# GpSimd makes the lower halves of the first expert weight slot; VectorE makes those of the second inside the expert stage

## The edit

GpSimd, behind its clearing work in the router, makes the lower halves of slot A of group 0 (two operations of 128 x 1024), as soon as ScalarE has made the upper halves. VectorE no longer makes lower halves in the router. It makes those of slot B of group 0 inside the expert stage, behind the two `xlo` of expert 0 (in the dense program ahead of slot A of group 1), and waits there first for GpSimd's two marks, so that the count of finished halves stays in order.

```diff
@@ Router.pool
         pool.memset(self.c.slot_tokens, 0.0).then_inc(self.cleared.sem, self.cleared.mark(self.layer))
         pool.wait_ge(self.cleared.sem, self.cleared.at(self.layer))
+        self.experts.lower_ahead(pool, 0)
@@ Router.vector
         dve.tensor_copy(c.table[:, 32:48], c.ps[:, 2, 32:48]).then_inc(self.vector_done, self.dve.mark("table"))
-        for p in range(2):
-            self.experts.lower_ahead(dve, p)
@@ FeedForward.vector
+        dve.wait_ge(c.lo_done, self.L0 + 2)
+        lower("B", 0)
         lower("A", 1)
```

## The program it belongs to

```python
def moe(h, w_router, b_router, w_gate, w_up, w_down):
    logits = jnp.einsum('...d,de->...e', h, w_router).astype(jnp.float32)
    scores = jax.nn.sigmoid(logits)
    ...
    gates = jnp.sum(jax.nn.one_hot(idx, N_EXPERTS, dtype=jnp.float32) * wts[..., None], axis=-2)
    g = jnp.einsum('...d,edf->...ef', h, w_gate)
    u = jnp.einsum('...d,edf->...ef', h, w_up)
    a = jax.nn.silu(g) * u * gates[..., None].astype(h.dtype)
    return jnp.einsum('...ef,efd->...d', a, w_down)
```

## Where the time went without the edit

| what | value |
| --- | --- |
| time, median of 3 runs | 2828.93 us (2825.93 to 2835.91) |
| the profiled execution's own time | 2832.11 us |
| its span | 2830.3 us |
| TensorE matmul, busy | 2646.9 us (94%) |
| VectorE, busy | 1959.4 us (69%) |
| ScalarE, busy | 1501.3 us (53%) |
| GpSimd, busy | 142.6 us (5%) |
| share of TensorE in the chain that ended last | 78% |

### One profiled run, no edit

The page is one execution under the profiler, slowest core; times in us unless marked ns, Lnnn a source line. Parts: engine busy times, 40 slices in busy tenths (PEclk is TensorE's granted clock), DMA queues, the critical chain, the costliest instruction groups (busy, mean ns, idle before and its releaser), DMA issues.

```text
span 2830.3 us, 52319 instructions
## 1 busy us (share of the span) xinstructions
PE 2646.9 (94%) x19702; PEld 2341.3 (83%) x19702; DVE 1959.4 (69%) x3468; ACT 1501.3 (53%) x2541; POOL 142.6 (5%) x174
## 2 busy tenths in 40 slices
PE   7988899997987999899899988999988899998999
PEld 5845578885776888698799988999988799997999
DVE  3167489997357999764677865678856667766677
ACT  3256378885256888654534465334732433455433
POOL 0000011100001110100000020000010000000000
PEclk9999999998998999899999999999989999999999
DMA  8371489996417999743255533555520255541553
GB/s 321 103 284 61 147 295 382 374 373 242 149 60 253 361 363 368 245 135 105 75 174 170 162 105 114 170 178 164 184 90 1 83 171 178 159 139 61 179 179 119
DMA packets 286582, 528.85 MB, mean 187 GB/s; under 512 B 14336, under 2 KB 207152, under 8 KB 285888
## 3 DMA queue, kind: packets, MB, share of 16 engines
q1 hardware_dynamic: 275472, 506.06, 51.7%
q0 software_dynamic: 9216, 12.61, 1.4%
q10 hardware_dynamic: 1712, 7.69, 0.7%
HBM read 526.21 MB, written 21.06 MB: 193 GB/s over the span
## 4 chain that ended last, share of the span: by engine, by line
PE 78%; DVE 6%; ACT 5%; issue 3%; DMA 1%; PEldq 0%; DVEq 0%; SPq 0%; ACTq 0%; PEld 0%; POOLq 0%
PE ps L2492 17%; PE ps L3073 6%; PE ps L3074 6%; PE ps L3075 6%; PE ps L2101 4%; PE ps L2103 4%; PE ps L2102 4%; PE ps L3093 3%; PE ps L3095 3%; PE ps L3094 3%; PE ps L2137 2%; PE ps L2138 2%; PE ps L2139 2%; PE ps L616 2%; PE ps L1013 1%
## 5 line engine op out<-in xcount | busy, mean ns | idle before, releaser
L2492 PE MATMUL ps<-H_part,W_hi 128*128 128x272 f32 (+2 forms) x2112 | 470.7, 303 | 22.3 <-DVE room_part L2930 9.7
L2297 DVE TENSOR_TENSOR W_lo<-ring,W_hi 128x1024 fp32r<-128x1024 f32 x376 | 443.5, 1221 | 31.3 <-ACT W_hi L2219 30.3
L3122 ACT ACTIVATE W_hi<-ring 128x1024 fp32r<-128x1024 f32 x264 | 263.1, 1049 | 294.4 <-PE ps L3095 186.0
L3073 PE MATMUL ps<-room_part,W_hi 128*128 128x272 f32 (+1 forms) x1408 | 404.6, 287 | 5.0 <-DVE room_part L2395 5.0
L3074 PE MATMUL ps<-room_part,W_hi 128*128 128x272 f32 (+1 forms) x1408 | 403.5, 287 | 0.0
L3075 PE MATMUL ps<-room_part,W_lo 128*128 128x272 f32 (+1 forms) x1408 | 402.8, 286 | 0.0
L2219 ACT ACTIVATE W_hi<-ring 128x1024 fp32r<-128x1024 f32 x376 | 376.6, 1052 | 35.0 <-PE ps L2103 12.7
L2492 PEld LDWEIGHTS ps<-H_part,W_hi 128*128 128x128 f32 x2112 | 352.0, 192 | 40.3 <-issue 26.7
L2492 PE MATMUL ps<-H_part,W_lo 128*128 128x272 f32 (+2 forms) x1216 | 359.2, 295 | 0.0
L3162 DVE TENSOR_TENSOR W_lo<-ring,W_hi 128x1024 fp32r<-128x1024 f32 x264 | 314.1, 1219 | 10.3 <-ACT W_hi L3122 9.4
L2465 DVE TENSOR_TENSOR W_lo<-ring,W_hi 128x1024 fp32r<-128x1024 f32 x186 | 224.4, 1245 | 118.6 <-ACT W_hi L2457 118.0
(11 more groups left out here) (553 smaller groups left out, 5257.2 us busy)
## 6 DMA issues: line engine op xcount, KB each, us to landing
ring<-in_w_expert SPq DMA_DIRECT2D x128, 1024.0 KB, 7.4
ring<-in_w_down SPq DMA_DIRECT2D x108, 1024.0 KB, 5.7
ring<-in_w_gate_up SPq DMA_DIRECT2D x88, 1024.0 KB, 5.1
ring<-in_w_mod SPq DMA_DIRECT2D x42, 1024.0 KB, 5.0
ring<-in_fox_w_in SPq DMA_DIRECT2D x32, 1024.0 KB, 5.8
ring<-in_gdn_w_in SPq DMA_DIRECT2D x16, 1024.0 KB, 5.9
ring<-in_gla_w_in SPq DMA_DIRECT2D x12, 1024.0 KB, 5.3
ring<-in_w_in_even SPq DMA_DIRECT2D x9, 1024.0 KB, 14.4
```

Source lines behind the costliest of these rows:

```text
L2297: dve.tensor_tensor(lo, c.ring[:, (self.g0 + p) % SLOTS, W], hi.bitcast(F32), ALU.subtract)\
L2492: mm = pe.matmul(self.out(i), a, b, start=(k == 0 and n_part == 0), stop=(k == KC - 1 and n_part == 2))
L3073: pe.matmul(out, wh[:, k, M], hi, start=(k == 0), stop=False)
```

## A guess before measuring

TensorE, busy 99.8 of 100 us inside the expert stage, passes entry shifts through to the end nearly whole. 2828.9 - 2.6 (second layer's entry) + 0.2 (cost) = 2826.5 us, range 2821 to 2833 us.

## Measured

About level: a run takes 0.19% more time than it did.

| | before | after |
| --- | --- | --- |
| time, median of 20 runs each | 2829.49 us (2822.95 to 2835.91) | 2835.29 us (2829.93 to 2839.59) |
| ratio of the runs, 95% interval | | 1.0019 [1.0013, 1.0026] |
| span of the profiled execution | 2830.3 us | 2832.3 us |

The kernel became slower by 0.19%, which is 5.4 us (3.7 to 7.4 us by the interval). The forecast was 2826.5 us with a range of 2821 to 2833 us. The change stays within 0.3%, as the forecast gave it an 88% chance to do, but it goes the other way and ends above the range. The two profiled executions differ by only 2.0 us. Each is one execution, and executions of one kernel differ by up to 13 us, so the spans don't carry the comparison. What can be compared is the stretch in which the change acts, measured in each trace from the same event to the same event.

A forecast was written before the change was run, and what follows sets the result against it.

The forecast's parts named there:

- the term for GpSimd: Router: GpSimd's two operations take about 5 us, end near 355.3 us before the fetch at 357.15; cost about 0, at most 0.5 us.
- the strongest way to the other side: GpSimd's traffic slows VectorE's routing chain, or its 3 us halves delay the fetch; 3 us lost per layer, about 2832 us.
- The entry to the second layer's expert stage: Without 4.62 us of lower halves, VectorE's entry ends about 875.0 us; first split starts about 876.9, not 879.56: 2.6 us gained.
- no gain: First layer's expert stage: VectorE already waits 3.38 us for its first token split, so its earlier entry gives nothing.
- whatever comes before: Second layer: VectorE's entry to the expert stage itself costs 5.77 us of "issue", regardless of the work ahead of it.
- Slot B's halves: Expert stage: slot B's lower halves, half of 4.62 us, follow the split and end before TensorE finishes slot A; cost about 0.

## Review

### Why the prediction was wrong

**Main cause.** The kernel got slower because GpSimd's two subtractions of 128x1024 hold up VectorE's chain of small routing operations, which ends in the route table that everything in the expert stage waits for. Two operations in each layer, which take about 0.2 us, were each held up by 2.1 to 2.2 us, nearly as long as one GpSimd subtraction takes (2.32 us). The table came 4.33 us later after ScalarE's first upper half in the first layer and 4.12 us in the second. Two such subtractions put alone into the kernel before, with nothing moved, gave 2836.5 us (1.0023 [1.0014, 1.0032]) where the change gave 2835.3 us (1.0019 [1.0013, 1.0026]). The change without GpSimd's part gave 2829.0 us (0.9998 [0.9989, 1.0007]).

**What blocks what.** It isn't GpSimd's being busy: five memsets at the same place left VectorE's operations with two SBUF inputs at 0.2 us each. Of the operations beside them they lengthened only the comparisons of an SBUF tensor with a column, from 1.65 to 3.88 us for eight; reductions with one SBUF input stayed at 0.2 us. And an operation with one of its inputs in PSUM wasn't lengthened by a GpSimd subtraction: the token split beside it took 0.69 us. The Trainium skill, "SBUF — State Buffer", section "Who interferes with whom", has this as a rule: VectorE and GpSimd share one pair of SBUF interfaces; a VectorE operation with two SBUF inputs contends with a GpSimd one that reads SBUF, not with one that only writes. The runs here agree with both parts (held up by 2.1 to 2.2 us beside subtractions, 0.2 us in all beside memsets). The same section says that VectorE's two-port modes contend with GpSimd. That would account for the comparisons held up by memsets, but in which mode they ran no run here shows.

**The step that failed.** It was the term for GpSimd: two operations of 2.45 us, done ahead of the fetch, "cost about 0, at most 0.5 us". Their duration was nearly right (2.32 us each), and they didn't hold back the fetch: GpSimd had been idle for 6.27 and 6.20 us when it began its first fetch. But the term asked only when GpSimd is done, not what its work does to the engine whose chain runs meanwhile. The prediction did name the right danger, as the strongest way to the other side, and priced it at 3 us a layer (about 2832 us in all) without working it out. It is 4.1 to 4.3 us a layer for the chain alone, and it came in every layer of both kernels that have such subtractions ahead of the table. The trace before held the evidence: next to a GpSimd operation on SBUF, VectorE's two subtractions took 4.14 us where they take 2.4 us alone.

**What was right.** The entry to the second layer's expert stage: with VectorE no longer running its four lower-half operations first, TensorE's first product came 2.53 us behind the first turning instead of 5.17 us, the 2.64 us that were forecast as 2.6 us. In the first layer it stayed at 2.52 us, no gain, also as forecast. The reason given was in part too strong: that entering the stage costs VectorE 5.77 us "whatever comes before". With the memsets or the extra subtractions added to the kernel before, that idle time was 4.60 and 4.90 us in the second layer. The gain didn't hang on it, since the entry had only to be over before ScalarE was done. Slot B's halves, moved behind the token split, held back nothing that the traces show: TensorE had no wait between its first product and the end of the first group. The times show no loss either that is clear of their noise: with the move, and no work on GpSimd, the kernel took 2829.0 us (3.1 us faster to 2.0 us slower than before).

**What was left out: the clock.** TensorE starts the products at 1.2 GHz, and the prediction has no term for when it gets 2.4 GHz. From the first product to the end of the first group none of the six traces shows a wait of TensorE, and yet this took 11.06 to 12.52 us: 11.1 us in both layers before, 12.4 and 12.3 us after. It goes by the granted clock, which reached 2.4 GHz 3.1 us behind the first product before and 5.7 to 5.9 us behind it after. An earlier start isn't the reason that these runs show: the stretch was also long where the product came later than before (12.52 us in the second layer with the two extra subtractions, 12.25 us in the first with the memsets). Why the rise comes when it does was not tried, and one trace of each kernel can't tell whether the +2.5 us belong to the change.

**The sum.** From ScalarE's first upper half to the first product, both layers: +8.45 us up to the table, -0.5 us to the fetch, -0.45 us to the turning, -2.64 us to the product, together +4.9 us. The measured difference is 5.4 us (3.7 to 7.4 us). The same sum for the other kernels:

| kernel | up to the first product | up to the group's end | measured (interval) |
| --- | --- | --- | --- |
| the change | +4.9 us | +7.4 us | +5.4 us (3.7 to 7.4) |
| two extra subtractions alone | +5.1 us | +7.0 us | +6.5 us (4.0 to 9.1) |
| five extra memsets alone | +0.9 us | +2.2 us | +2.5 us (0 to 5.1) |
| the change without GpSimd's part | -2.6 us | -1.4 us | -0.6 us (-3.1 to 2.0) |
| GpSimd's part behind the fetches | -3.2 us | -1.7 us | -3.7 us (-6.2 to -0.8) |

Both sums lie within the intervals, the one to the group's end for the change at the edge. So the term that failed, which measured +8.45 us instead of 0 to 0.5 us, and the gain of 2.64 us account for the result without the clock. Whether a part is given back later in the stages can't be told from one trace each. The prediction also started from a median of 3 runs, 2828.9 us, where 20 runs gave 2829.5 us.

**Where the work fits.** The same two subtractions on GpSimd, begun behind its first two token fetches, when the routing chain is over and VectorE's next operations read PSUM, gave 2825.5 us, 0.9987 [0.9978, 0.9997]. So the work itself does no harm on GpSimd; the place that the change gave it does. Whether GpSimd's help is worth more than the move alone stays open, since the interval of the move alone ([0.9989, 1.0007]) overlaps with it.

### What to carry to other kernels

Before giving work to GpSimd because it is idle, look at what VectorE does in that stretch: if GpSimd's work reads SBUF and VectorE has operations with two SBUF inputs, one of these can wait for each GpSimd instruction, as long as that takes. Comparisons of an SBUF tensor with a column can wait even for memsets. It costs most where VectorE runs a chain of tiny operations on the critical path. Put such work beside VectorE's reads of PSUM or its idle time. A place in the trace where both engines already overlap gives the price: compare the durations there with the mean of the same line.

### What the runs showed of the hardware that was not expected

- One VectorE operation is held up for each GpSimd instruction, and its time (rows of 2.2 to 2.5 us) follows the length of GpSimd's (2.3 us each; with one tile read twice 1.9 us each, and rows of 1.6 to 2.1 us). Where other small operations came between the two that were held up, they ran at 0.2 us.
- Memsets of GpSimd lengthen VectorE's comparisons of an SBUF tensor with a column (eight in 3.88 us, not 1.65 us), and neither its operations with two SBUF inputs nor its reductions (0.2 us each).
- VectorE's entry to the expert stage took 5.77 us without work in the second layer before, and at most 3.38 us in the first, where the same code was entered. With no lower halves ahead of it, the entry hid in the 6.6 to 8.0 us that VectorE waited for the tokens.
- GpSimd's two first token fetches took 1.96 and 1.90 us in the second layer while VectorE made lower halves, and 1.07 and 1.00 us after, where VectorE was idle. In the first layer they took 1.27 and 1.76 us before, and 1.21 and 1.01 us after.
